# A two-layer decoder step on eight cores: gates beside the value projection, cache pages inside the attention loop, values held still in both attentions, and unread matmuls at waits

### What does this kernel compute?

```python
def mla_attend(q_lat, q_pe, kv, q_pos):
    c_kv, k_pe = kv[..., :MLA_KV_LORA], kv[..., MLA_KV_LORA:]
    s = jnp.einsum('bqhc,btc->bhqt', q_lat, c_kv) + jnp.einsum('bqhr,btr->bhqt', q_pe, k_pe)
    s = s.astype(F32) * (MLA_NOPE + MLA_ROPE) ** -0.5
    s = jnp.where(k_pos[None, :] <= q_pos[:, None], s, -jnp.inf)
    p = jax.nn.softmax(s, axis=-1).astype(kv.dtype)
    return jnp.einsum('bhqt,btc->bqhc', p, c_kv)

# even_mixer (layer 0)
    c_q, kv_a, g_q, g_k, g_v, g_lr, g_r = split_cols(x @ w_in, SPLIT_A)
...
    log_a = jax.nn.log_sigmoid((g_lr @ w_gate2 + b_gate).astype(F32)).reshape(b_sz, l_len, GLA_HEADS, GLA_DK) / GLA_TAU
    o, s_fin = gla_chunked(gq, gk, gv, log_a, s0.astype(F32), math.gcd(l_len, GLA_CHUNK))
    o = rms_norm(o, g_norm) * jax.nn.silu(g_r.reshape(b_sz, l_len, GLA_HEADS, GLA_DV))
    out = jnp.concatenate([mla_out, o.reshape(b_sz, l_len, GLA_HEADS * GLA_DV)], axis=-1) @ w_out
```

### What does the change do?

- The gates' small matmuls (`pe_gate`) are issued after two units of the value projection, and the gate steps of VectorE stand between its evictions. The gate buffers move to other places, and the statistics of the RMS norm use five places of PSUM with one semaphore step.
- Values (`pe_value_unit`) come right after the value projection, with the decode step of the gated part between them; five key units come before the recurrence, three after it or at its end.
- The page stage is gone. `pe_decode_step`, `act_decode_step` and `dve_decode_step` hang a piece of the page work onto the units of the loop, 8 units for each of the 4 groups; two buffers hold pages where four did.
- Two heads of one row tile form a pair. Values are the held operand (128x64), the transposed weights move, and the two heads write partitions 0 to 63 and 64 to 127. The result is already transposed. The reciprocals are spread over the partitions by another matmul, and VectorE copies and multiplies. `pe_mix` and the transposes at the end of layer 1's attention are gone.
- `pe_warm` issues matmuls that nobody reads, in front of waits.
- In layer 1's projection the key slots come ahead of the query slots, and the splitting of weights starts at other units.

```diff
+        def pe_warm(pe, bank, n):
+
+            for _ in range(n):
+                pe.matmul(ps[:, bank, 0:256], ones, const[:, 0:256], start=True, stop=True)
...
                 for n in range(NT + 1):
                     u = half * (NT + 1) + n
+                    if u == 2:
+                        pe_gate(pe)
...
-            def values(u):
-                j, h = MU[u]
+            def values(p):
+
+                j, h = MU[2 * p]
                 _, rows, nb = Q_TILES[j]
-                pe.wait_ge(m_tc, u + 1)
-
-                if u >= 2:
-                    pe.wait_ge(m_oc, u - 1)
+                pe.wait_ge(m_tc, 2 * p + 2)
+                if p:
+                    pe.wait_ge(m_oc, p)
                 for b in range(2 * nb):
-                    mm = pe.matmul(ps[0:rows, 6 + u % 2, 0:64], PT[:, b * P:b * P + rows], V[:, b, h * 64:h * 64 + 64],
-                                   start=(b == 0), stop=(b == 2 * nb - 1))
+                    for e in range(2):
+                        pe.matmul(ps[64 * e:64 * e + 64, 6, 0:rows], V[:, b, (h + e) * 64:(h + e) * 64 + 64],
+                                  PT[e][:, b * P:b * P + rows], start=(b == 0), stop=(b == 2 * nb - 1))
+                pe.wait_ge(m_iv, 2 * p + 2)
+                for e in range(2):
+                    mm = pe.matmul(ps[64 * e:64 * e + 64, 6, P:P + rows], M_INV[p % 2][0:rows, e:e + 1].to_broadcast([rows, 64]),
+                                   ident[0:rows, 0:rows], start=True, stop=True)
                 mm.then_inc(m_o, 1)
...
             for u in range(len(MU)):
                 if u + 1 < len(MU):
+                    if u == 3:
+                        pe.wait_ge(kh_cp, 2 * NT)
                     scores(u + 1)
-                if u:
-                    values(u - 1)
+                if u >= 2 and u % 2 == 0:
+                    values(u // 2 - 1)
+                pe_decode_step(pe, u)
                 turn(u)
-            values(len(MU) - 1)
+            values(NPAIR - 1)
...
+        def pe_decode_step(pe, u):
+            n, i = group_step(u)
...
+            if i == 2:
+                pe_page_scores(pe, n, 0)
+            if i == 5:
+                pe_page_scores(pe, n, 1)
+            if i == 6:
+                pe_page_turn(pe, n)
+            if i == 7:
+                pe_page_values(pe, n)
+            if u >= X_AT:
+                pe_page_end(pe, u - X_AT)
...
+            if i in (0, 1, 3, 4):
+                for q in (0, 1):
+                    dve_page_turn(dve, n, i // 3, 2 * (i % 3) + q)
+            if i == 5:
+                dve_page_bound(dve, n)
...
+            def output(p):
+                j, h = MU[2 * p]
+                q0, rows, _ = Q_TILES[j]
+                dve.wait_ge(m_o, p + 1)
+                dst = OT[:, h // 2, q0:q0 + rows]
+                link("dve", dve, dve.tensor_copy(dst, ps[:, 6, 0:rows]))
+                dve.tensor_tensor(dst, dst, ps[:, 6, P:P + rows], ALU.mult).then_inc(m_oc, 1)
...
             pe_gv(pe)
-            pe_gate(pe)
-            pe_step_key(pe)
-            for x in QU[:2]:
-                pe_q_unit(pe, *x)
-            pe_step_state(pe)
-            for x in QU[2:QU_EARLY]:
-                pe_q_unit(pe, *x)
-            pe_step_out(pe)
+            for b in range(NT):
+                pe_value_unit(pe, b)
+                if b == 1:
+                    pe_step_key(pe)
+                if b == 3:
+                    pe_step_state(pe)
+                if b == 5:
+                    pe_step_out(pe)
+            for b in range(KEYS_EARLY):
+                pe_key_unit(pe, b)
             pe_gla(pe)
             pe.wait_ge(gn_r, NT + 1)
             end_phase("pe", pe)
+            pe_key_unit(pe, 7)
             begin_phase(pe, 1)
             pe_mla(pe)
             end_phase("pe", pe)
             begin_phase(pe, 2)
-            pe_pages(pe)
-            end_phase("pe", pe)
-            begin_phase(pe, 3)
-            pe_mix(pe)
             pe_out_a(pe)
```

More of the change, by code:

```diff
@@ L774, in pe_gla @@
                 mm.then_inc(g_kt, 1)
+            for x in QU[:QU_EARLY]:
+                pe_q_unit(pe, *x)
             pe.wait_ge(g_ktc, NGLU // 4)
@@ L893, in mask @@
                                          op0=ALU.min, op1=ALU.mult).then_inc(g_atc, 1)
+            for x in QU[:QU_EARLY]:
+                dve_q_unit(dve, *x)
             mask(0)
@@ L957, in build @@
         O_O = O_CQ
[L958 to L967, removed]
+        OT = at(O_O, 4, N0)
+        o = O_O + 4 * N0
@@ new lines, in build @@
+        o += 2 * Q_TILES[4][2] * P
+        KV = [at(f, GP, KVD) for f in (O_GV, o)]; o += GP * KVD
+        assert GP * KVD <= (NT + 1) * 512
+        HALVES = ((0, 5), (5, 4))
+        KVT = [[at(o + q * 4 * 32 * n, 4, 32 * n) for q in range(4)] for _, n in HALVES]
+        W_UKT = at(o, NH, KVL)
+        assert o + 16 * 32 * 5 <= O_MASK
+        o = O_CKV
+        PX, PTX = at(o, 4, P), at(o + 512, 4, P); o += 1024
+        OB = [at(o + q * KVL, KVL) for q in range(NG)]; o += NG * KVL
+        QREP, QBD = at(o, 9, NH), at(o + 72, 9, 32); o += 72 + 288
@@ new lines, in build @@
+        x_again = sem("x_again")
+        x_ps, x_cp, x_act, x_act_in, x_w1, x_w1e = (
+            sem(x) for x in ("x_ps", "x_cp", "x_act", "x_act_in", "x_w1", "x_w1e"))
+        cache_rows = io["cache"][0].rearrange("n (q t) c -> (n q) (t c)", t=GP // 2)
+        MU = [(j, 2 * m + e) for m in range(NH // 2) for j in (0, 3, 1, 5, 2, 4) for e in range(2)]
+        NPAIR = len(MU) // 2
+        G_AT = [5 + 8 * n for n in range(NG)]
+        X_AT = G_AT[-1] + 8
+        assert X_AT + 5 < len(MU)
@@ L983, in sp_mla, with group_step, sp_masks @@
+        def group_step(u):
+            return next(((n, u - a) for n, a in enumerate(G_AT) if 0 <= u - a < 8), (None, None))
+        def sp_masks(sp, i):
+            for j in MASK_GROUPS[i]:
+                _, rows, nb = Q_TILES[j]
+                sp.dma_start(MASK[j][0:rows, :], io["mask"][j, 0:rows, 0:2 * nb * P]).then_inc(mask_in[min(i, 1)], 16)
         def sp_mla(sp):
-            for dst, src in ((W_UK, io["w_uk"]), (W_UKT[0:64], io["w_ukt"]), (PTAB, io["ptab"]), (PIECE, io["piece"])):
+            for dst, src in ((PTAB, io["ptab"]), (PIECE, io["piece"])):
@@ new lines, in sp_mla @@
+            sp.wait_ge(row_out, 32)
+            end_phase("sp", sp)
+            for m in range(3):
+                if m == 2:
+                    sp_w(sp, S_OA + 2)
+                sp.wait_ge(m_o, 6 * (m + 1))
+                sp.dma_start(XN[:, 2 * m:2 * m + 2, :], io["xn"][:, 2 * m:2 * m + 2, :]).then_inc(x_again, 16)
+                sp.wait_ge(x_again, 16 * (m + 1))
+            sp.wait_ge(m_mask, len(MU) - 2)
+            sp_w(sp, S_OA + 1)
+            sp.wait_ge(m_o, NPAIR)
+            sp.dma_start(XN[:, 6:8, :], io["xn"][:, 6:8, :]).then_inc(x_again, 16)
@@ new lines, in pe_query_blocks, with pe_page_scores @@
+        def pe_query_blocks(pe):
+            pe.wait_ge(dq_cp, 1)
+            for cb in range(9):
+                ct, r = divmod(cb, 3)
+                for i in range(4):
+                    mm = pe.matmul(ps[32 * i:32 * i + 32, 7, cb * NH:cb * NH + NH], ident[0:96, 32 * r:32 * r + 32],
+                                   QDEC[0:96, ct, :], start=True, stop=True)
+            mm.then_inc(x_ps, 1)
+        def pe_page_scores(pe, n, half):
+            first, count = HALVES[half]
+            if n == 0 and half == 0:
+                pe.wait_ge(q_bd, 5)
+            pe.wait_ge(kt_done, 8 * n + 4 * half + 4)
+            if n and half == 0:
+                pe.wait_ge(o_cp, n)
+            for cb in range(first, first + count):
+                c = (cb - first) * 32
+                for j in range(4):
+                    mm = pe.matmul(ps[32 * j:32 * j + 32, 7, 0:P], QBD[:, cb, :], KVT[half][j][:, :, c:c + 32],
+                                   start=(cb == 0), stop=(cb == 8))
+            mm.then_inc(s_done, 1)
@@ new lines, in pe_page_turn, with pe_page_values @@
+        def pe_page_turn(pe, n):
+            pe.wait_ge(p_exp, 4 * n + 4)
+            for q in range(4):
+                mm = pe.transpose(ps[:, 7, q * P:q * P + P], PX[:, q, :], ident)
+            mm.then_inc(pt_ps, 1)
+        def pe_page_values(pe, n):
+            pe.wait_ge(pt_cp, n + 1)
+            for q in range(4):
+                for j in range(4):
+                    mm = pe.matmul(ps[32 * j:32 * j + 32, 7, 0:KVL], PTX[:, q, 32 * j:32 * j + 32],
+                                   KV[n % 2][:, 4 * j + q, 0:KVL], start=(q == 0), stop=(q == 3))
+            mm.then_inc(kv_used, 1)
@@ L1598, in between @@
                 def between(k):
+                    if u == 0 and k % 2 == 0:
+                        pe.wait_ge(mx_lo, k // 2 + 1)
                     if u == LN_UNIT[0] + 1 and k == KD * 5 // 8:
@@ L1658, in three_in_turn @@
                 for k in range(KD):
+                    if t == 0 and warm and k % 2 == 0:
+                        pe_warm(pe, 5, 2)
```

(56 more changed lines are left out.)

868 lines of the change are left out of this document (438 added, 430 removed).

### What did one profiled run look like?

One profiled execution on the slowest core, in us unless ns is written; L12 is line 12 of the kernel. 1 busy time (PEld: TensorE's weight loads), 2 busy tenths in 40 slices (PEclk: granted clock), 3 DMA queues, 4 the chain that ended last, 5 costly groups with the idle time before them and its releaser, 6 DMA issues.

```text
span 1647.4 us, 22931 instructions; the slowest of 8 cores (1625.0 to 1647.4 us)
## 1 busy us (share of the span) xinstructions
PE 1506.5 (91%) x9873; PEld 1360.9 (83%) x9873; DVE 539.9 (33%) x1050; ACT 443.7 (27%) x731; POOL 297.4 (18%) x231
## 2 busy tenths in 40 slices
PE   7999949889999669799999999999979999998997
PEld 7998926646666459799999999999969989778997
DVE  4012175525656634921110111112373111442002
ACT  2123044622333222532221122221243111232002
POOL 3322100000000002332323332332332122000000
PEclk9999968988999779999999999999979999786999
DMA  6112030030011401112212222212233322622862
GB/s 208 57 61 74 7 104 1 7 79 1 1 56 61 156 32 52 52 52 77 69 38 69 71 75 77 77 38 69 72 104 97 100 86 94 203 99 83 293 203 75
DMA packets 23508, 132.96 MB, mean 81 GB/s; under 512 B 3104, under 2 KB 4649, under 8 KB 12048
## 3 DMA queue, kind: packets, MB, share of 16 engines
q1 hardware_dynamic: 22256, 122.06, 23.0%
q0 software_dynamic: 1152, 9.44, 1.7%
HBM read 128.70 MB, written 2.79 MB: 80 GB/s over the span
## 4 chain that ended last, share of the span: by engine, by line
PE 82%; DVE 8%; ACT 4%; POOL 2%; issue 2%; DMA 1%; another core or an unknown queue 0%; SPq 0%; DVEq 0%; ACTq 0%
PE ps L361 17%; PE ps L363 17%; PE ps L362 17%; PE ps L2123 8%; PE ps L997 4%; PE ps L1020 3%; POOL w_lo_t L318 2%; PE ps L1008 2%; PE ps L701 2%; PE ps L1928 1%; ACT w_hi_t L309 1%; PE ps L1909 1%; PE ps L1029 1%; DVE area L1310 1%; PE ps L1039 1%
## 5 line engine op out<-in xcount | busy, mean ns | idle before, releaser
L318 POOL TENSOR_TENSOR w_lo_t<-ring,w_hi_t 128x512 fp32r<-128x512 f32 (+1 forms) x216 | 284.7, 1348 | 755.2 <-ACT w_hi_t L309 755.2
L361 PE MATMUL ps<-xh,w_hi_t 128*128 128x354 f32 (+6 forms) x1048 | 342.2, 327 | 12.1 <-POOL w_lo_t L318 12.1
L362 PE MATMUL ps<-xl,w_hi_t 128*128 128x354 f32 (+6 forms) x1048 | 340.2, 325 | 0.0
L363 PE MATMUL ps<-xh,w_lo_t 128*128 128x354 f32 (+6 forms) x1048 | 340.1, 325 | 0.0
L361 PEld LDWEIGHTS ps<-xh,w_hi_t 128*128 128x128 f32 x1048 | 203.2, 194 | 14.4 <-POOL w_lo_t L318 13.7
L362 PEld LDWEIGHTS ps<-xl,w_hi_t 128*128 128x128 f32 x1048 | 202.8, 193 | 0.5 <-issue 0.5
L363 PEld LDWEIGHTS ps<-xh,w_lo_t 128*128 128x128 f32 x1048 | 202.8, 193 | 0.0
L309 ACT CAST w_hi_t<-ring 128x2048 fp32r<-128x2048 f32 (+1 forms) x63 | 111.3, 1767 | 224.5 <-PE ps L363 164.9
L361 PE MATMUL ps<-hh,w_hi_t 128*128 128x354 f32 (+1 forms) x480 | 157.9, 329 | 11.1 <-DVE hl L1586 6.4
L362 PE MATMUL ps<-hl,w_hi_t 128*128 128x354 f32 (+1 forms) x480 | 156.1, 325 | 0.0
L363 PE MATMUL ps<-hh,w_lo_t 128*128 128x354 f32 (+1 forms) x480 | 156.1, 325 | 0.0
(11 more groups left out here) (319 smaller groups left out, 2013.2 us busy)
## 6 DMA issues: line engine op xcount, KB each, us to landing
ring<-in_w_fi SPq DMA_DIRECT2D x36, 1024.0 KB, 5.2
ring<-in_w_l SPq DMA_DIRECT2D x18, 1024.0 KB, 6.0
ring<-in_w_fo SPq DMA_DIRECT2D x24, 704.0 KB, 4.6
area<-in_w_fi SPq DMA_DIRECT2D x8, 1024.0 KB, 14.5
ring<-in_w_a SPq DMA_DIRECT2D x6, 1024.0 KB, 6.6
area<-in_w_fo SPq DMA_DIRECT2D x8, 704.0 KB, 4.5
ring<-in_w_oa SPq DMA_DIRECT2D x4, 1024.0 KB, 9.5
area<-in_xn SPq DMA_DIRECT2D x1, 2820.0 KB, 10.3
```

The costliest lines, as they stand in the source:

```text
L318: ins = pool.tensor_tensor(w_lo_t[:, s % 2, c], raw[:, s % 2, c], f32(w_hi_t[:, s % 2, c]), ALU.subtract)
L361: pe.matmul(out, lh[k], rh[k], start=(k == 0), stop=False)
L362: pe.matmul(out, lh[k], rl[k], start=False, stop=False)
L363: mm = pe.matmul(out, ll[k], rh[k], start=False, stop=(k == n - 1))
```

### What were the times without the change?

| | before |
|---|---|
| times, median of 3 (us) | 1681.41 (1660.16 to 1777.08) |
| the profiled execution's own time (us) | 1649.17 |
| its span, slowest core (us) | 1647.4 |
| spans of the 8 cores (us) | 1625.0 to 1647.4 |
| granted clock, mean of each core | 0.930 to 0.944 |
| PE busy | 1506.5 us (91%) |
| DVE, ACT, POOL busy | 539.9, 443.7, 297.4 us |
| chain that ended last | PE 82%, DVE 8%, ACT 4%, POOL 2%, issue 2% |

### What was predicted before the run?

Up to both layers' attention TensorE was taken as the bound where fed, but often starved. Terms 35 + 10 + 52 + 0 + 16 + 5 = 118 us took 1649 to about 1535 us; predicted 1540, range 1500 to 1595.

### What happened to the run time?

New time over old: 0.929, so faster.

| | before | after |
|---|---|---|
| times, median (us) | 1670.79 of 4 (1649.85 to 1777.08) | 1538.21 of 4 (1527.24 to 1546.63) |
| ratio after / before, 95% interval | | 0.929 (0.915 to 0.943) |
| profiled execution: its time, its span (us) | 1649.17, 1647.4 | 1546.63, 1544.5 |
| spans of its 8 cores (us) | 1625.0 to 1647.4 | 1517.1 to 1544.5 |
| PE busy, share of span | 91% | 96% |

The change makes the kernel 7% faster.

What follows compares the result with a forecast made beforehand.

Steps and rivals of the forecast that it cites:

- Gates beside the value projection, 35 us: Between value projection and recurrence: the gate chain moves under the value projection, and about 35 of the 43 us go.
- values, keys and rows, 10 us: Behind the gates: value and key products fill waits at a fuller clock, decode rows enter the loop; about 10 of 47 us.
- Pages and transposes, 52 us: Behind the loop: stages of 50 and 8 us vanish, a few us of copies remain, so about 52 us go.
- The loop, no net change: Layer 0's attention loop: turned products gain 30 us, 25 go back to page work, some 5 to VectorE; no net change.
- Why the turned product is cheap: Value products in the loop: two heads on different partition halves overlap; 65.4 us become about 35 with the reciprocals' products.
- Layer 1's attention, 16 us: Layer 1's attention: turned products give about 8 us of 75, and a rise of the 0.82 clock may give another 8.
- Unread matmuls, 5 us: Unread products elsewhere in the kernel give perhaps 5 us.
- The rival: Attention loop: page steps in VectorE's queue stall softmax, the clock sinks; 169 to 310 us, 1675 in all; slower 0.02.

### Why was the prediction right, and where its terms missed?

The prediction was 1540 us, and 1538.2 us were measured. A hit as close as this is in part luck. The four executions took 1527.2, 1530.1, 1546.3 and 1546.6 us, and the median is the middle between two in which all cores ended alike and two in which a pair or two of cores ended some 20 us later. Between the lowest executions of both kernels the gain is 123 us (1649.9 to 1527.2 us), where the prediction added up 118. That sum of six terms fits better than its terms do: the loop was off by 25 us, and a stretch that was not in the sum at all, layer 1's projection, gave 18 us the other way.

**The main cause of the gain.** TensorE sets the end of this kernel, and the change fills two places where it starved. Moved back alone, the gates made the kernel some 33 us slower: TensorE was busy 13.8 of 43 us there at a clock of 0.57. Moved back alone, the pages made it some 35 us slower: they took 79 us behind the loop and cost 39 us inside. (In the kernel before, pages and transposes took 59 us more between loop and output projection than now, so against it this part gives 59 - 39 = 20 us.) The loop can take them in because of the turned value products: with their operands turned back alone, it grew from 192 to 225 us at an equal clock. The order of layer 1's weight slots gives another 13 us and the unread matmuls some 4. These prices are each taken in the changed kernel and need not add up to the 130 us between the slowest core of before (1647.4 us) and an undisturbed core of after (1517.1 us). The move of the value and key products was not tested alone.

**Gates beside the value projection, 35 us, and values, keys and rows, 10 us: right.** The stretch fell by 55 us (170.8 to 115.8 us). With the gates alone put back it was 153.6 us, so they give 38; some 5 of these come back in the value projection, which ends at 201.5 us with the gates in it and at 196.8 without: 33 net. The other 17 us of the stretch are what the value, key and recurrence work gained, which now runs at a clock of 0.99 where the last 47 us of it ran at 0.83, and the products for the new token's row, which moved into the loop. How the 17 us divide was not told apart by a run.

**Pages and transposes, 52 us: right, slightly low.** 64.7 us became 6.0 between the last transposes of the loop and the output projection, so 59 us.

**The loop, no net change: this step missed.** It grew from 167.0 to 192.4 us. The prediction let the turned products give 30 us, the pages take 25 and VectorE 5. Of these only the TensorE work of the pages was right. The value products fell from 65.4 us busy to 33.2, but with 8.9 us for the spread reciprocals they came to 42 us and not to the 35 foreseen. The loop without pages took 153 us, 14 less than before and not 30: the value products gave 32, the reciprocals took 9, and the products for the new token's row and query, which were not in this term, took 8. And the pages took 39 us, not 30: 27 us of TensorE work (170.5 against 143.2 us busy), about as said, and 12 us of new idle time in place of VectorE's 5. Of the loop's 21.5 us of idle time in the changed kernel, 13.0 are one wait: the value products of a pair stand behind VectorE's copy of the turned weights, and that copy stands in one queue with page transposes, reciprocals and outputs. Without the pages the same wait was 6.0 us. These are TensorE's longest waits in the loop on core 4:

```profile
PE ps L1283 <- DVE area L1489: 13.0, 13, 1.5
PE ps L1270 <- ACT area L1346: 3.5, 5, 2.3
PE ps L1186 <- ACT area L1312: 2.3, 3, 1.0
```

VectorE went to 131.8 busy of 192 us, near the 145 that was foreseen; its load was read rightly, its price in waits (5 us) was not.

**Why the turned product is cheap: right, but not the whole of it.** The prediction took it from the page scores, where products on different quarters of the partitions overlapped. With the order of the products alone changed, so that neighbours write the same half, the loop took 207 us in place of 192, and a product 0.192 us in place of 0.122. The Trainium skill, in "TensorEngine Tiling (Array Packing)", section "When to Use Tiling", advises for a moving operand of 64 columns to swap the two operands and to tile by columns, two tiles side by side; the trace agrees, with 0.240 us a product before and 0.122 after. With the operands turned back as well, the loop took 225 us, so by its length 15 of 33 us are the order and 18 the form: 128x64 held and 128 columns moved, in place of 128x128 and 64. Why the form alone is cheaper, no run shows.

**Layer 1's attention, 16 us: right on most cores, by another share.** It took 82 us on the five cores of before that ran it at 0.76 and 68 us on the three at 0.93, and takes 64 to 67 us now. So at a like clock the change gave some 3 us where the prediction had 8 for the turned products, and the clock gave some 14 on the slower cores where it had 8. Taking all unread matmuls out left it at 65 to 68 us, so they are not what keeps the time down there; with the operands turned back it took 75.6 to 77.4 us. Which part of the change ended the stretches at the low clock in it was not told apart by a run.

**Layer 1's projection: not in the sum at all.** The prediction read the clock of 0.74 at the layer norm ahead of it but not the waits behind it. The stretch fell from 207 to 212 us down to 194. With the old order of slots and the old halves of the buffer for split weights put back alone it took 207 us, and TensorE waited 11.0 us, six times, for GpSimd's low parts of the weights, where it waits 1.8 us now, twice: in the old order a key slot used the same half as the value slot that was split just ahead of it, and had to wait until that one's products were done.

**Unread matmuls, 5 us: about right.** Without all 67 of them undisturbed cores ended some 4 us later in the mean (1525.5 against 1521.1 us), less than the 14 us by which the cores of one kernel differ.

**The rival**, a loop of 310 us because page work in VectorE's queue stalls the softmax chain and the clock sinks, did not come: VectorE's queue cost waits of 1.5 us at the longest (13.0 us in 13 waits), and the clock in the loop was 0.95. Half of it is real, though: with 33 us more of TensorE work in the loop the clock could fall, and two cores of one execution ran it at 0.95 and 0.84, in 225 and 247 us.

### What carries over to other kernels?

Put a long chain of other engines under a stretch that keeps TensorE fed: here it was worth 33 us, for a stretch of 43 us in which TensorE was busy 13.8 at a clock of 0.57. Work folded into a full loop is not free, and its price is its TensorE time plus the waits that it makes in the queue of the engine that both share; here 27 and 12 us. Where two products have 64 columns on one side each, try to hold that side and let them alternate between the halves of the partitions: here the order alone was worth 15 us of a loop of 192, with the same operands.

### What did the runs show of the hardware that was not expected?

A third value of the granted clock appeared beside the two levels 0.5 and 1.0 (1.2 and 2.4 GHz): 0.81, flat, with TensorE busy nearly all the time. In the profiled execution of the changed kernel cores 0, 1, 6 and 7 fell to it at 1379 to 1381 us and stayed there for 159 to 160 us, almost to the end; the feed-forward part and the rest behind layer 1's attention took 174 us there and 151 us on the others. That is nearly the whole difference between 1517 to 1523 us and 1543 to 1545. Core 7, and core 6 of an execution without the unread matmuls:

```profile
1417.00:1447.00 30.00, 30.00 (x228) 30.00 (x227) 2.03 (x7) 1.96 (x7) 0.00 (x0) 0.81 0.78 247
```

```profile
615.00:765.00 150.00, 150.00 (x830) 149.85 (x829) 21.69 (x41) 35.21 (x48) 44.99 (x36) 0.81 0.17 59
775.00:925.00 150.00, 147.04 (x895) 146.45 (x894) 16.76 (x32) 25.27 (x28) 45.34 (x38) 0.99 0.21 72
```

The second pair of rows shows it in layer 0's feed-forward part, where it ended after 162 us while TensorE went on as busy as before. In the four profiled executions that show it, of eight, it came for two neighbouring cores at a time (0 and 1, 2 and 3, 4 and 5, 6 and 7), for 159 to 162 us each time. In some executions without a trace all four cores of a die ended late (with the pages behind the loop, cores 0 to 3 at 1638.0 to 1654.7 us and the others at 1555.5 to 1561.2); whether their stretches came together is not shown. The Trainium skill, in "TensorE: Matmul & The Clock Gate", section "Seeing it yourself", tells of a peak-current limiter that takes a whole die to 13/16 of the clock and holds it while the load lasts. The level agrees (0.81 here, and 13/16 is 0.8125); in these traces the extent and the end do not: pairs of cores were hit, with the other pair of the die at 1.0 (cores 4 and 5 from 615 to 765 us, beside core 6 of the second pair of rows), and where it came early, it ended under unbroken load.

Products on different halves of the partitions do not only overlap, they can start out of the order in which they were issued. With the products of the first half issued ahead of those of the second, the 8 value products of one pair leave 16 records (core 4; start and length in us, L1287 the products with the reciprocals). After the 13th a product with the reciprocals starts on the first half, and the last value products, which stand ahead of it in the queue but write the second half, start behind it:

```profile
401.23 1.25 PE L1283 MATMUL ps<-area 128*64 128x128 f32 x13 [1.20 <-DVE area L1489]
402.21 0.32 PE L1287 MATMUL ps<-const,area 128*64 128x128 f32 x1
402.31 0.27 PE L1283 MATMUL ps<-area 128*64 128x128 f32 x1
402.37 0.27 PE L1287 MATMUL ps<-const,area 128*64 128x128 f32 x1
402.43 0.38 PE L1283 MATMUL ps<-area 128*64 128x128 f32 x2
402.64 0.38 PE L1287 MATMUL ps<-const,area 128*64 128x128 f32 x2
```

So it is in 16 of the 24 pairs on this core, and in none of 24 where the products alternate between the halves or where the operands are turned back and both products write all rows. Lines whose records stand in between one another count some time twice: that line went from 8.9 to 15.6 us busy and the value products from 33.2 to 50.1, 23.6 us together, while TensorE's busy time in the loop rose by 14.8 us.
